# Twenty-eight expert steps in place of thirty, six experts loaded without ranking, and operands laid out in whole blocks

**Trace summary.** How to read it: one execution, slowest core, us unless ns; L and a number is a source line. 1 busy time by engine, 2 the same in 40 slices (tenths; PEclk the granted TensorE clock), 3 DMA queues, 4 the chain that set the end, 5 groups by cost and what they waited for, 6 DMA issues and landing times.

```text
span 1793.5 us, 26673 instructions
## 1 busy us (share of the span) xinstructions
PE 1734.2 (97%) x10708; PEld 951.9 (53%) x10709; DVE 626.1 (35%) x1574; ACT 370.9 (21%) x654; POOL 0.3 (0%) x5
## 2 busy tenths in 40 slices
PE   7999999999999999999899999999999999999997
PEld 6555778754444444444375557787544444444442
DVE  4943512154422222222368444121544222222223
ACT  1023421021111111111220244100211111111111
POOL 0000000000000000000000000000000000000000
PEclk9999999999999999999989999999999999999999
DMA  8332363667999999999834233536579999999994
GB/s 318 147 141 94 113 216 110 251 248 270 402 423 422 425 423 423 413 412 422 311 127 180 101 111 125 188 136 255 241 274 404 423 423 421 423 423 413 414 421 186
DMA packets 68615, 523.36 MB, mean 292 GB/s; under 512 B 7437, under 2 KB 16013, under 8 KB 33165
## 3 DMA queue, kind: packets, MB, share of 16 engines
q1 hardware_dynamic: 68492, 521.64, 72.3%
HBM read 520.57 MB, written 1.05 MB: 291 GB/s over the span
## 4 chain that ended last, share of the span: by engine, by line
PE 85%; DMA 8%; DVE 3%; ACT 1%; SPq 1%; issue 1%; DVEq 0%; ACTq 0%
PE ps L1091 21%; PE ps L669 18%; PE ps L677 15%; PE ps L1099 11%; PE ps L1064 6%; PE ps L1135 5%; DMA arena<-in_moe_w_dram 4%; DMA half_slot<-in_moe_w_dram 2%; PE ps L1043 1%; DMA arena<-in_w_g_dram 1%; PE ps L1009 1%; PE ps L963 1%; SPq L552 1%; PE ps L795 1%; PE ps L1116 1%
## 5 line engine op out<-in xcount | busy, mean ns | idle before, releaser
L1091 PE MATMUL ps<-arena,wide 128*32 128x512 f32 x2432 | 367.8, 595 | 0.0
L669 PE MATMUL ps<-wide,arena 128*128 128x256 f32 x1152 | 260.6, 388 | 15.0 <-DMA arena<-in_w_ab_dram 10.7
L669 PEld LDWEIGHTS ps<-wide,arena 128*128 128x128 f32 x1152 | 222.4, 195 | 47.3 <-DMA arena<-in_w_ab_dram 10.4
L1099 PE MATMUL ps<-arena,PT 128*32 128x512 f32 x1216 | 201.6, 600 | 1.4 <-DMA arena<-in_moe_w_dram 1.3
L1091 PEld LDWEIGHTS ps<-arena,wide 128*32 128x32 f32 x2432 | 103.6, 111 | 182.7 <-issue 182.5
L1939 DVE SCALAR_TENSOR_TENSOR y_slots<-ps,slot_gate,y_slots 128x512 fp32r<-128x512 f32 x118 | 88.6, 751 | 264.5 <-ACT y_slots L1423 264.5
L677 PE MATMUL ps<-arena,wide 128*128 128x512 f32 (+1 forms) x384 | 155.6, 561 | 0.0
L1091 PE MATMUL ps<-norm,wide 128*32 128x512 f32 (+1 forms) x672 | 155.0, 592 | 0.0
L1135 PE MATMUL ps<-y_slots,pickT 128*128 128x512 f32 x472 | 140.3, 419 | 5.0 <-DVE y_slots L1939 5.0
L1423 ACT ACTIVATE y_slots<-ps,slot_gate 128x512 fp32r<-128x512 f32 x118 | 81.3, 689 | 308.2 <-PE ps L1099 308.2
L1091 PE MATMUL ps<-wide 128*32 128x512 f32 x640 | 140.8, 592 | 0.0
(11 more groups left out here) (273 smaller groups left out, 1631.5 us busy)
## 6 DMA issues: line engine op xcount, KB each, us to landing
arena<-in_moe_w_dram SPq DMA_DIRECT2D x86, 2048.0 KB, 13.6
arena<-in_moe_w_dram SPq DMA_DIRECT2D x86, 1024.0 KB, 17.0
norm<-in_moe_w_dram SPq DMA_DIRECT2D x22, 2048.0 KB, 14.9
wide<-in_moe_w_dram SPq DMA_DIRECT2D x20, 2048.0 KB, 12.3
x<-in_moe_w_dram SPq DMA_DIRECT2D x22, 1024.0 KB, 17.4
half_slot<-in_moe_w_dram SPq DMA_DIRECT2D x40, 512.0 KB, 16.7
third<-in_w_g_dram SPq DMA_DIRECT2D x6, 2048.0 KB, 8.5
arena<-in_w_g_dram SPq DMA_DIRECT2D x6, 2048.0 KB, 7.9
```

What stands on the lines that cost most here:

```text
L669: last = pe.matmul(out[:, i * T:(i + 1) * T], w[:, k, c * P:(c + 1) * P], act[:, k, :], start=(k == 0), stop=(k == kc - 1))
L1091: last = pe.matmul(ps[rows, 6, :], xg[:, p // BATCH % 2, k, s + rows.start:s + rows.stop], w13[:, k, :, :], start=(k == 0), stop=(k == KD ...
L1099: last = pe.matmul(ps[rows, bank, :], hT[:, p % 2, j, rows], w_down[v % E_SLOTS][j][:, h * BANK:(h + 1) * BANK], start=(j == 0), stop=(j = ...
```

**Old kernel.**

| what | before |
| --- | --- |
| time, median of 3 runs | 1792.39 us (1788.79 to 1795.57) |
| profiled execution, own time | 1795.41 us |
| its span | 1793.5 us |
| PE busy | 1734.2 us (97%) |
| DVE busy, ACT busy | 626.1 us (35%), 370.9 us (21%) |
| read from HBM | 520.57 MB, mean 291 GB/s |
| steps of both layers (evictions at L1418) | 60 |
| steps of layer 0, begin of the first to the norm behind the last | 420.5 to 890.1 us |

**Reference program.**

```python
D_MODEL, SEQ, DEPTH, N_EXPERTS, TOPK, D_EXPERT = 1024, 256, 2, 64, 8, 256

def moe(x, router_w, router_b, w1, w3, w2, ws1, ws3, ws2):
    ...
    s = jax.nn.sigmoid((xt @ router_w).astype(jnp.float32))
    sb = s + router_b.astype(jnp.float32)
    ...
    _, eidx = lax.top_k(jnp.where(emask, sb, -jnp.inf), TOPK)
    w = jnp.take_along_axis(s, eidx, -1)
    w = w / jnp.sum(w, -1, keepdims=True) * ROUTED_SCALE
    gates = jnp.sum(jax.nn.one_hot(eidx, N_EXPERTS, dtype=jnp.float32) * w[..., None], -2).astype(x.dtype)
    ...
        h = jax.nn.silu(jnp.einsum("nd,edf->nef", xb, w1)) * jnp.einsum("nd,edf->nef", xb, w3)
        return jnp.einsum("nef,efd->nd", h * gb[..., None], w2)
    ...
    shared = (jax.nn.silu(xt @ ws1) * (xt @ ws3)) @ ws2
    return (y.reshape(N, D) + shared).reshape(B, T, D)

for l in range(DEPTH):
    h = hybrid_mixer(x, positions, ...)
    x = layer_norm(DN_ALPHA * x + h, ln1_g[l], ln1_b[l])
    h = moe(x, ...)
    x = layer_norm(DN_ALPHA * x + h, ln2_g[l], ln2_b[l])
```

**Change tried.** Six experts instead of five stand outside the ranking (FIXED), with 13 seats in all; 58 are ranked, of which the first gets 4 seats, ranks 1 to 8 three, 9 to 30 two and 31 to 56 one, where it was ranks 1 to 12 three, 13 to 35 two and 36 to 57 one. That makes 28 steps with 112 seats in place of 30 with 120. The up weights of the sixth expert are loaded once the shared expert's up products are done, before the order is known. The read of the number of further rounds and the branch stand ahead of the last scatters. Rows of the weights and of x are laid out in blocks of 128, so that turns and splits read contiguous columns. The keys of the selected and windowed branches are turned two groups at a time, 128 columns wide, from a copy with the first group repeated behind the second; that takes 8 matmuls of a layer away and puts three copies where there was one.

```diff
@@ -41,14 +41,14 @@
 WIDTHS = (CH, CH, RH * RDK, RH * RDK, RH * RDV, RH * RDV, NH * DH) + (NG * DH,) * 6 + (NH * 3, 3 * D)
 (Z_CA, Z_CB, Z_RQ, Z_RK, Z_RV, Z_RG, Z_NQ, Z_KC, Z_VC, Z_KS, Z_VS, Z_KW, Z_VW, Z_NG, Z_MG, D_IN) = \
     [sum(WIDTHS[:i]) for i in range(len(WIDTHS) + 1)]
-ZN = Z_MG - Z_RQ
-(N_NQ, N_KC, N_VC, N_KS, N_VS, N_KW, N_VW, N_NG, N_RQ, N_RK, N_RV, N_RG) = \
-    [z - Z_NQ for z in (Z_NQ, Z_KC, Z_VC, Z_KS, Z_VS, Z_KW, Z_VW, Z_NG)] + \
-    [Z_MG - Z_NQ + z - Z_RQ for z in (Z_RQ, Z_RK, Z_RV, Z_RG)]
+Z_WIDTHS = (NH * DH, NG * DH, NG * DH, (NG + 1) * DH, NG * DH, (NG + 1) * DH, NG * DH, NH * 3, RH * RDK, RH * RDK,
+            RH * RDV, RH * RDV)
+(N_NQ, N_KC, N_VC, N_KS, N_VS, N_KW, N_VW, N_NG, N_RQ, N_RK, N_RV, N_RG, ZN) = \
+    [sum(Z_WIDTHS[:i]) for i in range(len(Z_WIDTHS) + 1)]
 
 NATURAL = {"nq": (Z_NQ, BANK), "kv": (Z_KC, BANK), "kw": (Z_KW, Z_MG - Z_KW), "rq": (Z_RQ, BANK), "rk": (Z_RK, BANK),
            "rv0": (Z_RV, BANK), "rv1": (Z_RV + BANK, BANK), "rg0": (Z_RG, BANK), "rg1": (Z_RG + BANK, BANK)}
-Z_AT = {"nq": N_NQ, "kv": N_KC, "kw": N_KW, "rq": N_RQ, "rk": N_RK, "rv0": N_RV, "rv1": N_RV + BANK,
+Z_AT = {"nq": N_NQ, "rq": N_RQ, "rk": N_RK, "rv0": N_RV, "rv1": N_RV + BANK,
         "rg0": N_RG, "rg1": N_RG + BANK}
 W_IN_BLOCKS = {**{f"ab{h}": [(z + h * 2 * P, 2 * P) for z in (Z_CA, Z_CB)] for h in range(2)},
                **{n: [block] for n, block in NATURAL.items()},
@@ -75,19 +75,19 @@
     mine = TURNS[n][0] in BY_DVE
     return mine, sum((turn[0] in BY_DVE) == mine for turn in TURNS[:n + 1])
 
-FIXED = 5
+FIXED = 6
 SEATS = 4
 SEAT = P // SEATS
 
-def expert_steps(count, of_three, of_one, wide_ranks=12, last_two=35):
-
-    three, two, one = iter(range(1, wide_ranks + 1)), iter(range(wide_ranks + 1, last_two + 1)), iter(range(57, last_two, -1))
-    steps, left = [[(59, 2), (60, 2)], [(61, 2), (62, 2)], [(63, 3), (58, 1)]], wide_ranks
+def expert_steps(count, of_three, of_one, wide_ranks=8, last_two=30):
+
+    three, two, one = iter(range(1, wide_ranks + 1)), iter(range(wide_ranks + 1, last_two + 1)), iter(range(56, last_two, -1))
+    steps, left = [[(58, 2), (59, 2)], [(60, 2), (61, 2)], [(62, 3), (57, 1)]], wide_ranks
     for p in range(len(steps), count):
         if p == of_one:
             steps.append([(0, SEATS)])
         elif p in of_three:
-            steps.append([(next(two), 2), (next(one), 1), (next(one), 1)])
+            steps.append([(63 if p == 3 else next(two), 2), (next(one), 1), (next(one), 1)])
         elif left:
             steps.append([(next(three), 3), (next(one), 1)])
             left -= 1
@@ -95,7 +95,7 @@
             steps.append([(next(two), 2), (next(two), 2)])
     return steps
 
-STEPS = expert_steps(30, (3, 12, 25, 28, 29), 27)
+STEPS = expert_steps(28, (3, 5, 11, 17, 18, 21, 23, 25, 27), 24)
 ORDER = [NE - FIXED + i for i in range(FIXED)] + [r for step in STEPS for r, _ in step if r < NE - FIXED]
 assert sorted(ORDER) == list(range(NE)) and all(sum(n for _, n in step) == SEATS for step in STEPS)
 NTH_LOAD = {r: 1 + n for n, r in enumerate(ORDER)}
@@ -119,7 +119,7 @@
 SLOT_LOADS = NE // E_SLOTS + 1
 assert PAIRS % BATCH == 0 and NE % E_SLOTS >= ARENA_SLOTS - 1
 Z0 = 2 * SLOT
-G0 = Z0 + TT * (Z_MG - Z_RQ)
+G0 = Z0 + TT * ZN
 TAIL = G0 + 3 * KD * T
 ARENA = ARENA_SLOTS * EXPERT
 
@@ -397,7 +397,7 @@
         assert expert_numbers == list(range(expert_numbers[0], expert_numbers[-1] + 1))
 
         moe_w13, shared_w13 = a["moe_w13"], a["shared_w13"]
-        moe_w2 = a["moe_w2"].rearrange("l e (p j) n -> l e p j n", j=2)
+        moe_w2 = a["moe_w2"]
 
         at = {name: n for n, name in enumerate(LOADS)}
 
@@ -578,11 +578,11 @@
                 load_down(3, 3)
                 load_down(5, 5)
                 sp.wait_ge(up_done, TT)
+                load_up(6, 0)
                 sp.wait_ge(order_ready, 1)
                 sp.sem_inc(left_layer, 1)
-                next_up(E_SLOTS)
                 sp.wait_ge(pair_used, 1)
-                next_down(E_SLOTS)
+                load_down(6, 0)
                 sp.wait_ge(x_used, 1)
                 load_down(4, 4)
                 for p in range(PAIRS):
@@ -645,7 +645,7 @@
             def turn_tokens(src, t):
 
                 for k in range(KD):
-                    last = pe.transpose(ps[:, 4 + 2 * t + k // 4, (k % 4) * P:(k % 4 + 1) * P], src[:, t, k::KD], ident)
+                    last = pe.transpose(ps[:, 4 + 2 * t + k // 4, (k % 4) * P:(k % 4 + 1) * P], src[:, t, k * P:(k + 1) * P], ident)
                 return last
 
             def load_ready(name):
@@ -729,13 +729,16 @@
                 last.then_inc(nq_turned, 1)
                 z_block("rv0", 0)
                 pe.wait_ge(nq_ready, TT)
-                for b, off in enumerate((N_KS, N_KW, N_KC, N_VC)):
+                for b, off in enumerate((N_KS, N_KW)):
+                    for first in range(2):
+                        for t in range(TT):
+                            pe.transpose(ps[:, 4 + b, (first * TT + t) * P:(first * TT + t + 1) * P],
+                                         z[:, t, off + first * DH:off + (first + 2) * DH], ident)
+                for b, off in enumerate((N_KC, N_VC)):
                     for g in range(NG):
                         for t in range(TT):
-                            at_t, keys = (g * TT + t) * P, z[:, t, off + g * DH:off + (g + 1) * DH]
-                            last = pe.transpose(ps[0:DH, 4 + b, at_t:at_t + P], keys, ident)
-                            if b < 2:
-                                pe.matmul(ps[DH:P, 4 + b, at_t:at_t + P], keys, ident, start=True, stop=True)
+                            last = pe.transpose(ps[0:DH, 6 + b, (g * TT + t) * P:(g * TT + t + 1) * P],
+                                                z[:, t, off + g * DH:off + (g + 1) * DH], ident)
                 last.then_inc(nk_turned, 1)
                 pe.wait_ge(conv_normed, 1)
                 for k in range(KC):
@@ -793,7 +796,7 @@
                         for odd in range(2):
                             rows = slice(odd * DH, (odd + 1) * DH)
                             last = pe.matmul(ps[:, 2 + odd, j * keys:(j + 1) * keys], nqT[rows, t, g * HPG // 2 + j, :],
-                                             nkT[rows, br, g, 0:keys], start=True, stop=True)
+                                             nkT[rows, br, (g + odd) % 2, 0:keys], start=True, stop=True)
                     last.then_inc(at_scores, 1)
 
                 def turn_probs(u):
@@ -983,7 +986,7 @@
                     for j in range(2):
                         for t in range(TT):
                             last = pe.transpose(ps[:, 6, (j * TT + t) * P:(j * TT + t + 1) * P],
-                                                hidden[:, t, j::2], ident)
+                                                hidden[:, t, j * P:(j + 1) * P], ident)
                     last.then_inc(hidden_turned, 1)
 
                 def residual(t, h, first=False):
@@ -1143,13 +1146,14 @@
                     step_down(p - 1, 0).then_inc(y0_done, 1)
                     step_down(p - 1, 1, 5).then_inc(pair_used, 1)
                     pe.wait_ge(listed_ready, 1)
-                    wanted = rounds_wanted(pe)
+                    return rounds_wanted(pe)
+
+                def last_scatters(p):
                     pe.wait_ge(y0_ready, p)
                     scatter(p - 1, 0).then_inc(half_scattered, 1)
                     pe.wait_ge(y1_ready, p)
                     scatter_tokens(p - 1, 1, 0, last_slots).then_inc(half_scattered, 1)
                     scatter_tokens(p - 1, 1, 1, last_slots).then_inc(scattered, 1)
-                    return wanted
 
                 def pair_step(p, batch, m, has):
                     nxt, prev = (m + 1) % (2 * BATCH), (m - 1) % (2 * BATCH)
@@ -1225,8 +1229,11 @@
                     pe.sem_inc(wait_passed, 1)
 
                 with pe.If(wanted > 0):
+                    last_scatters(PAIRS)
                     further_rounds(pe, wanted, pair_round)
                     pe.sem_inc(experts_done, 1)
+                with pe.If(wanted < 1):
+                    last_scatters(PAIRS)
                 pe.sem_inc(left_experts, 1)
 
         @block.scalar
@@ -1253,11 +1260,19 @@
 
                 def z_block(name, t):
                     turn_done(act, name, t)
-                    src, to, cols = ps[:, NTH[name, t] % 2, :], Z_AT[name], NATURAL[name][1]
-                    if name == "kw":
-                        act.activation(z[:, t, N_NG:N_NG + NH * 3], src[:, N_NG - N_KW:cols], ACT.Sigmoid)
-                        cols = N_NG - N_KW
-                    copy(z[:, t, to:to + cols], src[:, 0:cols], z_written)
+                    src = ps[:, NTH[name, t] % 2, :]
+                    if name == "kv":
+                        act.activation(z[:, t, N_KC:N_KS + NG * DH], src[:, 0:3 * NG * DH], ACT.Copy)
+                        act.activation(z[:, t, N_KS + NG * DH:N_VS], src[:, 2 * NG * DH:2 * NG * DH + DH], ACT.Copy)
```

(36 more changed lines are left out.)

**Predicted.** The expert loop was to turn from bound by TensorE to bound by loads: 1792.4 - 37 (steps) - 2 (turning matmuls and branch) + 1 (clock) = 1754 us, between 1738 and 1773.

**Effect.** Change in run time: -0.77%.

The changed kernel takes 1778.03 us (median of 5 runs, 1774.57 to 1780.12) against 1792.39 us (median of 5 runs too, 1788.79 to 1795.57); the ratio is 0.9923, with a 95% interval of 0.9908 to 0.9938. It is faster by 0.8%, clear of the noise but less than the 2% from which "faster" is counted here, and by 14 us where 38 were forecast; the time lies above the range given. The profiled executions have spans of 1793.5 and 1776.2 us, 17.3 us apart; that of before was itself 3.0 us over its median (1795.41 against 1792.39). No further round ran in either layer.

A forecast was written before the change was run, and what follows sets the result against it.

The forecast's parts named there:

- further round: Expert loop, the way to the other side: 8 seats fewer force three further rounds, giving 1845 us; slower had chance 0.08.
- The steps: Expert loop of both layers: two steps fewer each, limited by loads, save 18.6 us a layer, 37 us in all.
- the work behind the last load: End of a layer's expert loop: last load lands near 865 us, then 6.2 us of down products, eviction and scatter precede the norm.
- the clock: TensorE in the expert loop: waits for loads may let the clock fall and give about 1 us back.
- The branch: Ahead of the last scatters, behind an eviction: a small gain, within some 2 us for both layers together with fewer turning matmuls.
- The turns: Around the expert loop: eight turning matmuls fewer a layer on a busy TensorE, with the branch some 2 us for both layers.
- The sixth expert's load without the order: Before the expert loop: loading it early gains nothing, as its load was done before step 0 ended anyway.
- the contiguous operands: Around the expert loop: operands laid out contiguously were taken as nil, as were three copies in place of one.

**Why the prediction was wrong in size and right in direction.**

**The main cause.** The steps gained 12.1 us (6.3 in layer 0, 5.8 in layer 1) where I forecast 37. Two steps fewer are 30.7 us of TensorE's work a layer, and 24 to 25 us of that came back as waits for weights and as products at half clock behind them. No weights had been removed: the DMA engines were full before (1.01 of their time, 419 GB/s from 460 to 860 us) and stayed full (1.01, 422 GB/s). With a sixth of the bytes taken out of layer 1, its 28 steps took 430.4 us instead of 460.3, at a clock of 1.00 instead of 0.97. With the old table of 30 steps put into the changed kernel the time was 1790.91 us against 1778.03, so the table with the sixth expert is worth 10 to 13 us (2.5 us of the difference in its trace lie at the branch at the end) and not 37.

**The step that failed: the work behind the last load.** I saw that the loads would become the limit, added up their bytes (the last one landing near 865 us), and let 6.2 us of work follow that landing, down to the norm; of these, 3.6 us are the last down products. That gave 18.6 us a layer. Measured from step 0's start, the loads ended about where I put them: the DMA engines of the changed kernel, in 40 slices from 860 to 890 us, fall idle some 4 us in, at about 864 us.

```profile
DMA  9999950000008999998999899998996000013919
```

That is 448 us after step 0 began, and I had 444.5. But the last down product ended at 877.3 us, 13 us after the last landing and not 3.6, and the landing wasn't what it waited for. The last expert's down weights can be asked for only when its home is free, that is when step 25 of 0 to 27 is done, and then TensorE still has the rest of step 26, the up products of step 27 and all that stands behind them to do. The chain at the last wait for a load (L1102, down products) and at the up products behind it and the last ones (L1094), then the issue of the last load:

```profile
796.37 3.64 PE ps L1102 x16
800.01 7.64 PE ps L1094 x64
...
861.06 6.87 PE ps L1094 x64
```

```profile
858.35 0.33 SPq L546 DMA_DIRECT2D x<-in_moe_w_dram  x1
```

The last load was asked for at 858.35 us, 18.9 us before the last down product ended; in the kernel before it was 867.47 and 887.5 us, 20.0 us. By the code that tail goes with the six homes and the order of a step, so I'd expect no shorter table to take it away; no run changed the number of homes. The last wait for a load in layer 0 ended at 796.4 us, and the 80.9 us from there, some five steps, went without another one. In layer 1 the last wait of more than 0.4 us ended at 1682.4 us, 81 us before the last down product did; the very last one, of 0.20 us, ended 33 us before. Cutting the loads of the last three experts of layer 1 to an eighth gained nothing (1780.06 us), as this says and as my sum denied. A load sum must look at each step in turn: what has to have landed by then, plus the steps that still follow it.

**The waits cost more than their length.** Waits for weights in the stretch from 430 to 860 us of layer 0 grew from 6.6 to 23.2 us, 16.6 us more. The time that the steps take above 15.36 us each grew by 24.4 us (467.1 - 30 x 15.36 = 6.3 before, 460.8 - 28 x 15.36 = 30.7 after). Part of the difference is the clock: behind the wait of 4.38 us that ended at 796.4 us the 16 down products took 3.64 us instead of 1.85 and the 64 up products 7.64 instead of 6.87, some 2.6 us more. The granted clock from 796 to 800 us was 0.50, the lower of its two levels of 1.2 and 2.4 GHz, after those 4.38 us without a product. I gave the clock 1 us in all. The Trainium skill, in the page "TensorE: Matmul & The Clock Gate" (Part 1: The HAM clock gate), says that the throttled state is the default and that activity releases it, with 1.2 and 2.4 GHz as its two levels. The trace agrees: 3.64 is about twice 1.85, and with a sixth of the bytes gone from layer 1, where few waits were left, the granted clock of its steps was 1.00.

**The branch: wrong in sign.** I counted the branch ahead of the last scatters as a small gain, hidden behind an eviction. It cost about 5 us: with it put back behind the scatters the kernel took 1771.89 us against 1778.03, and in the traces the way from layer 0's last down product to the next layer's first product took 13.9 us against 19.3. TensorE issues nothing for about 5 us at the branch in either place in layer 0 (5.50 us before, 4.72 us after). Behind the scatters that time lies beside VectorE's layer norm, which the next turn needs anyway; ahead of them the norm itself waits, since the last scatter feeds it. The eviction that was to hide it takes only 1.5 us. The trace of the kernel before has those 5.50 us of issue ahead of the token turn, and my sum made no use of them. The Trainium skill, in the page "Runtime: NRT & Kernel Launch" (Instruction fetch mechanics), says that a taken branch whose target isn't among the instructions at hand must wait until they are fetched by DMA. The trace agrees: in layer 0 of the changed kernel a packet of 16 KB of the instruction queue starts at 879.30 us, 2.0 us into the stall, and takes 0.92 us, and the scatter follows its end by 1.8 us. With the next layer's 4 MB asked for only after the scatters, that packet started before the last down product ended, and the stall was 1.88 us instead of 4.72. At the end of layer 1, where no weights are under way, the packet of the changed kernel starts 2.7 us before the last down product ends, and there is no stall.

**The turns: too small.** I gave the eight matmuls less a layer, with the branch, 2 us for both layers, and read no row for them. With the old turns put back alone the kernel took 1785.85 us, 7.8 us more; 6.6 us of that stand in the two mixers by its trace and 1.6 us at the branch at the end of layer 1. In the trace before, eight transposes in a row take 0.9 us, but eight pairs of a transpose and a plain matmul 4.7 us.

**What held.** The sixth expert's load without the order changed nothing that TensorE waited for; its step is the fourth, and the first wait for a load comes at 490 us, ahead of the down products of the fifth. No further round ran, and the branch aside nothing points at a cost or a gain of the contiguous operands, which I took as nil: put back alone, the table, the turns and the branch change the median by +12.9, +7.8 and -6.1 us, 14.6 in sum, and the whole change is worth 14.4. No run put the layout back by itself. The sum put right, by the stretches of the two traces and the run with the old turns: 1793.5 - 12.1 (steps) - 6.6 (turns) + 5.7 (branch) gives 1780.5 us, 4.3 us above the profiled 1776.2. Nearly all of that lies in the mixer of layer 1. Its first 128 products took 29.76 us instead of 30.79 (with the granted clock at 0.94 instead of 0.90), and one group of 32 behind a load wait 7.17 instead of 8.86. Both look like the clock's timing; that was not tested. Such a spread also stands between builds: with the branch put back alone those 128 products took 27.86 us.

**What to carry to other kernels.**

When TensorE and the loads are both near full, a cut in TensorE's work alone is worth only the slack between them. Find it step by step (what must have landed by this step, and how many steps follow), since in a ring of buffers the last load can only be asked for once its buffer is free, here 19 to 20 us before the last down product ended. A branch on a run-time value belongs where another engine's work covers it, and behind whatever that engine waits for. Price a removed instruction by the stretch of time that it and its neighbours fill in the timeline, not by the mean of its kind.

**What the runs showed of the hardware that I had not expected.**

- A transpose and a plain matmul of the same 64 columns into the two halves of the partitions, in turn, took 4.7 us for eight pairs, where eight transposes of 128 columns took 0.9 us.
